# Sample rows of the dense products over TensorE's four column groups, summed by a second product

### What is the reference?

```python
D_MODEL = 1024; SEQ = 512; DEC_BATCH = 8; RET_HEADS = 4; RET_DK = 256; RET_DV = 512
def retention_mixer(h, pos, s0, w_in, w_out):
    proj = h @ w_in                                   # 1024 -> q 1024, k 1024, v 2048, g 2048
    ...
    q = rotary(q.reshape(B, S, RET_HEADS, RET_DK), pos)
    k = rotary(k.reshape(B, S, RET_HEADS, RET_DK), pos) * (RET_DK ** -0.5)
    ...
    o, s = retention_scan(q, k, v, s0)
    ...
    return (jax.nn.silu(g) * o) @ w_out, s

def ssm_mixer(h, h0_re, h0_im, w_in, ..., w_glu):
    u = (h @ w_in)                                    # 1024 -> 1024
    ...
    z = jax.nn.gelu(y.reshape(B, S, D)).astype(h.dtype)
    a, gt = jnp.split(z @ w_glu, 2, axis=-1)          # 1024 -> 2048
    return a * jax.nn.sigmoid(gt), hs_re[:, -1], hs_im[:, -1]
```

### What does the change do?

The 8 sample rows of a dense product are padded with zeros to 32 (`hT` grows by 24 columns). `sample_parts` gives each of four 32-column groups of TensorE two of the eight matmuls, so that a PSUM bank holds four partial sums on 128 partitions; ScalarE copies them to SBUF, and `sample_sum` adds them with one matmul against the selection matrix `sel`. The order of the groups in the heads, of the input products and of the gated unit changes so that a prompt tile stands between the two; the sample's value product moves ahead, so that the sample states start sooner, and rotation goes tile by tile. The parameter loads of the state-space layer share one semaphore. `sel` gets a place of its own, and `HEAD_LINKS` counts the longer chain of steps.

```diff
+NORM_TILES = [[0, 1, 2, 3, TP], LAST_FIRST, [0, 1, 2, 3, TP], [0, TP, 1, 2, 3], [0, 1, 2, 3, TP]]
 NORM_BANKS = [[4, 5, 6, 7], [4, 5, 6, 7], [6, 7], [4, 5, 6, 7]]
+
+PADDED = TP * P + 32
+HEAD_ORDER = [(0, 0), (0, TP), (0, 1), (0, 2), (1, TP), (0, 3), (1, 0), (1, 1), (1, 2), (1, 3), (2, 0), (2, TP),
+              (2, 1), (2, 2), (2, 3)]
+HEAD_PLACE = {group: n for n, group in enumerate(HEAD_ORDER)}
+PARTS_BEFORE = {0: 0, 3: 1, 10: 2}
+HEAD_GROUPS = 3 * TILES
+SSM_ORDER = [(0, 0), (0, 1), (0, 2), (0, 3), (1, 0), (0, TP), (1, 1), (1, TP), (1, 2), (1, 3)]
+PARTS_SSM = ADA_BLOCKS + 3 * HEADS
+PARTS_GLU = PARTS_SSM + 2
+GLU_ORDER = [0, TP, 1, 2, 3]
 
 SAMPLE_PARTS = {8: 0, 10: 1, 12: 2, 13: 3}
...
@@ -584,19 +607,23 @@
                                        cT0[half, k, 8 * c + q], start=(k == 0), stop=(k == 1))
             mm.then_inc(k_ps, 1)
 
-        def ssm_pe(pe, transposes, z_transposes, block_rows):
+        def ssm_pe(pe, transposes, z_transposes, block_rows, sample_parts, sample_sum):
 
             def inputs(n):
-                b, t, rows = n // TILES, n % TILES, ROWS[n % TILES]
-                if t == 0:
-                    pe.wait_ge(w_ld[b], 32 * ((W_SSM + b) // 2 + 1))
-                if b == 0:
+                b, t = SSM_ORDER[n]
+                if n == 0:
+                    pe.wait_ge(w_ld[0], 32 * (W_SSM // 2 + 1))
+                if n < TP:
                     pe.wait_ge(hT_done, 2 * TILES * 2 + 2 * t + 2)
                 if n >= 2:
                     pe.wait_ge(u_done, n - 1)
-                for c in range(KC):
-                    mm = pe.matmul(ps[0:rows, n % 2, :], hT[:, c, t * P:t * P + rows], block_rows(b)[:, c, :],
-                                   start=(c == 0), stop=(c == KC - 1))
+                if t == TP:
+                    pe.wait_ge(part_done, PARTS_SSM + b + 1)
+                    mm = sample_sum(4 + b, ssm_sums[:, b])
+                else:
+                    for c in range(KC):
+                        mm = pe.matmul(ps[:, t % 2, :], hT[:, c, t * P:(t + 1) * P], block_rows(b)[:, c, :],
+                                       start=(c == 0), stop=(c == KC - 1))
                 mm.then_inc(u_ps, 1)
 
             for i in range(TP - 1):
@@ -605,7 +632,12 @@
                 inputs(n)
             for i in range(TP - 1, TILES):
                 transposes(2, i)
-            for n in range(TP - 1, 2 * TILES):
+            inputs(TP - 1)
+            pe.wait_ge(hT_done, 2 * TILES * 3)
+            pe.wait_ge(w_ld[1], 32 * ((W_SSM + 1) // 2 + 1))
+            for b in range(2):
+                sample_parts(2 + b, block_rows(b))
+            for n in range(TP, 2 * TILES):
                 inputs(n)
             pe.wait_ge(u_done, 2 * TILES)
             pe.wait_ge(h2_ld, 32)
...
@@ -679,21 +711,25 @@
             z_transposes()
             pe.wait_ge(hT_done, 2 * TILES * 4)
             for n in range(2 * TILES):
-                j, i, t = n // TILES, n - TILES, LAST_FIRST[n % TILES]
-                rows = ROWS[t]
+                j, i, t = n // TILES, n - TILES, GLU_ORDER[n % TILES]
+                rows_of = [glu_late[b] if j else block_rows(b) for b in range(2)]
                 if n % TILES == 0:
                     for b in range(2):
                         if j == 0:
                             pe.wait_ge(w_ld[b], 32 * (W_GLU // 2 + 1))
                         else:
                             pe.wait_ge(t_ld[b], 16 * BL + 16)
+                        sample_parts(4 + b, rows_of[b])
                 if n >= 2:
                     pe.wait_ge(glu_done, n - 1)
                 for b in range(2):
-                    for c in range(KC):
-                        mm = pe.matmul(ps[0:rows, 2 * (n % 2) + b, :], hT[:, c, t * P:t * P + rows],
-                                       (glu_late[b] if j else block_rows(b))[:, c, :],
-                                       start=(c == 0), stop=(c == KC - 1))
+                    if t == TP:
+                        pe.wait_ge(part_done, PARTS_GLU + 2 * j + b + 1)
+                        mm = sample_sum(2 * (n % 2) + b, glu_sums[:, b])
+                    else:
+                        for c in range(KC):
+                            mm = pe.matmul(ps[:, 2 * (n % 2) + b, :], hT[:, c, t * P:(t + 1) * P], rows_of[b][:, c, :],
+                                           start=(c == 0), stop=(c == KC - 1))
                 mm.then_inc(glu_ps, 1)
                 if i >= 2:
                     transposes(3, i - 2)
...
+            def padding():
+
+                act.activation(hT[:, :, NTOK:PADDED], spread(zeros[:, 0:PADDED - NTOK], 1, KC), ACT.Copy)
+
             def z_transposed():
                 for n in range(2 * TILES):
                     t, half = n // 2, n % 2
...
@@ -1324,25 +1365,29 @@
             act.wait_ge(constv, 1)
             for i in range(TILES):
                 squares(0, i)
+            padding()
             for i in range(TILES):
                 transposed(0, i)
 
             def head_act(head):
 
                 act.wait_ge(y_done, head * 2 * TILES + 1)
-                for n in range(3 * TILES):
-                    j, t = n // TILES, (n - 1) % TILES
+                for n, (j, t) in enumerate(HEAD_ORDER):
                     rows = ROWS[t]
-                    act.wait_ge(proj_ps, head * 3 * TILES + n + 1)
-                    act.activation(proj[0:rows, t, j * BW:(j + 1) * BW], ps[0:rows, n % 2, :], ACT.Copy)\
+                    if n in PARTS_BEFORE:
+                        act.wait_ge(part_ps, head * 3 + PARTS_BEFORE[n] + 1)
+                        act.activation(head_sums, ps[:, 5, :], ACT.Copy).then_inc(part_done, 1)
+                    act.wait_ge(proj_ps, head * HEAD_GROUPS + n + 1)
+                    bank = 6 if t == TP else (TP * j + t) % 2
+                    act.activation(proj[0:rows, t, j * BW:(j + 1) * BW], ps[0:rows, bank, :], ACT.Copy)\
                        .then_inc(proj_done, 1)
-                    if n == TILES + 1:
+                    if (j, t) == (1, TP):
                         act.wait_ge(qk_ps, head * TILES + 1)
...
@@ -1530,6 +1575,18 @@
                     if n:
                         modulation_rows(n - 1)
 
+            def sample_parts(bank, rows):
+
+                for c in range(KC):
+                    j = c % 4
+                    mm = pe.matmul(ps[32 * j:32 * j + 32, bank, :], hT[:, c, TP * P:PADDED], rows[:, c, :],
+                                   start=(c < 4), stop=(c >= 4))
+                mm.then_inc(part_ps, 1)
+
+            def sample_sum(bank, sums):
+
+                return pe.matmul(ps[0:NS, bank, :], sel[:, 0:NS], sums, start=True, stop=True)
+
...
@@ -1547,23 +1604,28 @@
 
                 pe.wait_ge(y_done, head * 2 * TILES + 1)
 
-                def project(j, i):
-
-                    n, slot, t = j * TILES + i, j % 2, (i - 1) % TILES
-                    rows = ROWS[t]
-                    if i == 0:
-                        pe.wait_ge(w_ld[slot], head * 64 + 32 * (W_HEADS // 2 + j // 2 + 1))
+                def group(n):
+
+                    j, t = HEAD_ORDER[n]
+                    if n in PARTS_BEFORE:
+                        k = PARTS_BEFORE[n]
+                        pe.wait_ge(w_ld[k % 2], head * 64 + 32 * (W_HEADS // 2 + k // 2 + 1))
+                        if n == 0:
+                            pe.wait_ge(hT_done, 2 * TILES)
+                        sample_parts(5, block_rows(k % 2))
                     if n >= 2:
-                        pe.wait_ge(proj_done, head * 3 * TILES + n - 1)
+                        pe.wait_ge(proj_done, head * HEAD_GROUPS + n - 1)
+                    if t == TP:
+                        pe.wait_ge(part_done, head * 3 + ADA_BLOCKS + j + 1)
+                        mm = sample_sum(6, head_sums)
                     else:
-                        pe.wait_ge(hT_done, 2 * TILES)
-                    for c in range(KC):
-                        mm = pe.matmul(ps[0:rows, n % 2, :], hT[:, c, t * P:t * P + rows], block_rows(slot)[:, c, :],
-                                       start=(c == 0), stop=(c == KC - 1))
+                        for c in range(KC):
+                            mm = pe.matmul(ps[:, (TP * j + t) % 2, :], hT[:, c, t * P:(t + 1) * P], block_rows(j % 2)[:, c, :],
+                                           start=(c == 0), stop=(c == KC - 1))
                     mm.then_inc(proj_ps, 1)
 
                 def sample_query():
-                    pe.wait_ge(rot_done, head * 2 + 1)
...
 
-                for i in range(TILES):
-                    project(0, i)
-                project(1, 0)
-                project(1, 1)
+                for n in range(HEAD_PLACE[1, TP] + 1):
+                    group(n)
                 sample_query()
                 outer(0)
-                for b, (j, i) in enumerate(((1, 2), (1, 3), (1, 4), (2, 0), (2, 1), (2, 2), (2, 3), (2, 4))):
-                    project(j, i)
+                for b in range(NS):
```

(119 more changed lines are left out.)

### What does the profiler show before the change?

One profiled execution on the slowest core, in us unless ns is written; L12 is line 12 of the kernel. 1 busy time (PEld: TensorE's weight loads), 2 busy tenths in 40 slices (PEclk: granted clock), 3 DMA queues, 4 the chain that ended last, 5 costly groups with the idle time before them and its releaser, 6 DMA issues.

```text
span 4578.0 us, 31609 instructions
## 1 busy us (share of the span) xinstructions
PE 3664.5 (80%) x9682; PEld 1475.9 (32%) x9682; DVE 2423.0 (53%) x5842; ACT 683.7 (15%) x1660; POOL 2069.4 (45%) x2197
## 2 busy tenths in 40 slices
PE   5699999998877777777778947699677777877778
PEld 1233333334422222223223334345222222332223
DVE  3223132323876677677852246225866677778641
ACT  1111011011011111111111131111111111111112
POOL 0200001010577776776775200002677767777764
PEclk9799999998999999999999975799899999999999
DMA  9722213131899999999999441215999999999997
GB/s 306 255 103 74 96 55 138 41 106 51 298 406 409 409 409 396 402 409 386 409 407 396 155 77 22 102 51 180 372 409 409 409 400 409 400 404 393 409 405 268
DMA packets 413829, 1285.99 MB, mean 281 GB/s; under 512 B 59734, under 2 KB 83446, under 8 KB 412639
## 3 DMA queue, kind: packets, MB, share of 16 engines
q0 software_dynamic: 309312, 1126.31, 63.1%
q1 hardware_dynamic: 95864, 155.13, 10.7%
q10 hardware_dynamic: 8500, 2.70, 0.3%
HBM read 1255.20 MB, written 28.79 MB: 280 GB/s over the span
## 4 chain that ended last, share of the span: by engine, by line
PE 38%; DMA 21%; POOL 19%; DVE 11%; issue 8%; ACT 1%; SPq 1%; ACTq 0%; POOLq 0%; DVEq 0%
DMA arena<-in_peer_v_dram,arena 11%; POOL arena L1205 10%; PE ps L1561 9%; POOL w L1205 9%; PE ps L1729 9%; DMA w<-in_peer_u_dram,arena 8%; DVE arena L2091 3%; PE ps L1659 3%; PE ps L694 3%; PE ps L1709 3%; DVE w L2091 2%; DMA w<-in_w_ada_dram 2%; PE ps L598 2%; PE ps L675 1%; PE ps L1580 1%
## 5 line engine op out<-in xcount | busy, mean ns | idle before, releaser
L1729 PE MATMUL ps<-arena 128*128 128x512 f32 x4096 | 1999.7, 620 | 621.5 <-DMA arena<-in_peer_v_dram,arena 532.9
L2091 DVE CUSTOM_DVE_ANT_0 w<-w,ps 128x1024 f32<-128x1024 f32 x896 | 1089.6, 1217 | 699.3 <-DMA w<-in_peer_u_dram,arena 697.7
L1729 PEld LDWEIGHTS ps<-arena 128*128 128x128 f32 x4096 | 722.7, 192 | 1874.0 <-DMA arena<-in_peer_v_dram,arena 1168.1
L1205 POOL DMA_INDIRECT arena<-in_peer_v_dram,arena x1040 | 988.5, 950 | 470.8 <-PE ps L1729 242.3
L1205 POOL DMA_INDIRECT w<-in_peer_u_dram,arena x912 | 860.0, 943 | 281.2 <-issue 247.2
L1417 ACT ACTIVATE arena<-ident,arena 128x128 f32<-128x128 f32 x1024 | 393.8, 398 | 1598.3 <-PE ps L1729 1573.5
L1561 PE MATMUL ps<-w,hT 128*128 128x512 f32 (+1 forms) x960 | 429.6, 604 | 3.1 <-DVE arena L1912 2.7
L1167 POOL DMA_DIRECT2D out_dram<-arena x32 | 23.3, 729 | 608.5 <-DVE arena L1865 470.4
L1146 POOL TENSOR_TENSOR rstd<-var,mhalf 128x1 f32<-128x1 f32 x25 | 18.5, 753 | 587.7 <-DVE var L1768 587.7
L1709 PE MATMUL ps<-hT,w 128*128 128x512 f32 x512 | 279.7, 639 | 1.4 <-ACT arena L1382 1.4
L1561 PEld LDWEIGHTS ps<-w,hT 128*128 128x128 f32 (+1 forms) x960 | 161.5, 172 | 270.3 <-issue 268.7
(11 more groups left out here) (286 smaller groups left out, 2915.7 us busy)
## 6 DMA issues: line engine op xcount, KB each, us to landing
w<-in_w_ada_dram SPq DMA_DIRECT2D x48, 1024.0 KB, 7.5
w<-in_ret_w_in_dram SPq DMA_DIRECT2D x24, 1024.0 KB, 7.2
out_dram<-arena POOLq DMA_DIRECT2D x36, 512.0 KB, 3.3
arena<-in_peer_v_dram,arena POOLq DMA_INDIRECT x1040, 10.7
arena<-in_state_ret_dram POOLq DMA_DIRECT2D x32, 512.0 KB, 5.0
w<-in_peer_w_q_dram SPq DMA_DIRECT2D x16, 1024.0 KB, 7.3
w<-in_peer_u_dram,arena POOLq DMA_INDIRECT x912, 11.1
w<-in_ret_w_out_dram SPq DMA_DIRECT2D x8, 1024.0 KB, 6.0
```

Source lines behind the costliest of these rows:

```text
L1205: pool.indirect_dma_start(ring[:, slot, :], None, table, bass.IndirectOffsetOnAxis(ap=index, axis=0)).then_inc(landed_sem[slot], 16)
L1729: mm = pe.matmul(ps[:, bank + half, :], diag[:, n % DIAGS], v_ring[:, n % RING, half * BW:(half + 1) * BW], start=(n % NE == 0), stop=(n % ...
L2091: dve.tensor_tensor_reduce(row, row, h_ps, 1.0, 0.0, ALU.mult, ALU.add, acts[:, j % 2, s:s + 1]).then_inc(u_used, 1)
```

### How long did it take before?

| | before |
|---|---|
| time, median of 3 | 4577.08 us (4572.12 to 4577.54) |
| the profiled execution's own time | 4579.63 us |
| its span in the profile | 4578.0 us |
| TensorE (PE) busy | 3664.5 us, 80% |
| VectorE (DVE) busy | 2423.0 us, 53% |
| ScalarE (ACT) busy | 683.7 us, 15% |
| GpSimd (POOL) busy | 2069.4 us, 45% |
| dense products of the heads (L1561) | 429.6 us, 960 records |
| dense products of the state-space layer (L598 and two of L694) | 71.1 + 69.5 + 69.0 us, 480 records |

### What was predicted before the run?

TensorE was taken to set the pace where the change acts. Eighteen sample products at 4.2 us less each make 76 us, less 3 us for small costs, giving 4504 us, range 4488 to 4530.

### What happened to the run time?

The kernel now needs 1.4% less time.

| | before | after |
|---|---|---|
| time, median | 4574.85 us (4572.12 to 4577.54, 4 runs) | 4510.29 us (4504.45 to 4515.00, 4 runs) |
| ratio after/before | | 0.9858, 95% interval 0.9841 to 0.9875 |
| span of the profiled execution | 4578.0 us | 4502.9 us |
| TensorE busy | 3664.5 us | 3587.6 us |
| all 18 sample products | 18 at about 7.1 us | 37.2 us of parts and 18.1 us of sums |

The change is worth 65 us by the medians. The profiled execution after is the fastest of its four, and the one before lies above its median, so the two traces are 75 us apart; 5 us of that come before the first head, in a stage that waits for weight transfers and that the change hardly touches: in the five traces of kernels with the changed form of this stage it took 232.6, 235.7, 239.6, 240.5 and 241.5 us, so that a difference of 5 us there is no gain.

What follows compares the result with a forecast made beforehand.

Steps and rivals of the forecast that it cites:

- One sample product goes from 7.1 us to 1.9 + 1.0 us: Heads (12), state-space input (2), gated unit (4): each sample product saves 4.2 us of TensorE time, 76 us in all.
- ScalarE's copy of the parts is hidden: Heads and gated unit: the new 0.6 us copy hides behind a prompt product or product pair, so should cost nothing.
- All of it lies on the path: Heads wait for each other, the state load starts after the input products, the gated unit has no gaps: all savings count.
- The sample-state steps come earlier: Sample state updates: one step shrinks from about 11 us to 5, still fitting two 0.74 us VectorE updates and a 5 us load.
- 3 us for padding copies, hand-overs and small waits: Allowance of 3 us taken off the predicted saving for these small costs.
- The strongest way to the other side: Heads and state-space layer: clock a tenth lower returns some 100 us, about 4600 us; slower overall given 0.03.

### Why was the prediction right, and which term was mis-sized?

The time was forecast at 4504 us (4488 to 4530) and was 4510.3 us, from 4574.9 before; the gain was forecast at 73 us and was 65. The main cause of the gain is the one forecast: the sample products of eight rows cost TensorE as much as prompt products of 128 rows, and the column groups took that off. With the eight-row products put back in their old form and the new order kept, the kernel took 4588.7 us, against 4513.9 us for the changed kernel on the same chip: 75 us for 18 products.

- *One sample product goes from 7.1 us to 1.9 + 1.0 us, 4.2 us less, 18 times, 76 us.* Right. The timeline after shows 1.92 us for the eight matmuls over four groups and 1.02 us for the sum. Eight matmuls in 1.9 us instead of 7.1 is a factor of 3.7. The Trainium skill (TensorEngine Tiling (Array Packing), Theoretical Speedup) says up to four times for a dimension of at most 32, and the trace agrees. The Trainium skill (TensorEngine Tiling (Array Packing), Key Properties) says that a change of the tiling mode drains TensorE; in the timeline the next full-width product starts 1.85 us after the start of the eight narrow matmuls, without an idle entry, so if there is such a drain its price is within what is counted here as busy.
- *ScalarE's copy of the parts is hidden by the prompt product between parts and sum.* Right: 0.0 us of idle time before the sums. With the sum put right behind its parts in the heads, TensorE waited 8.9 us over 12 sums, and the kernel took 4526.5 us, 12.5 more than the changed kernel beside it.
- *All of it lies on the path.* Right: the state-space input gained 9.7 us (1.6 of them by the clock) with the 27 us wait for the state load unchanged behind it, and the gated unit 16.5 us.
- *The sample-state steps come earlier, one of them is short, and the updates and loads still fit.* Right as far as it goes; no step waits for an update or a load. What it left out is what else the place of the steps did. Before, a prompt product stood between the sample's value product and the first step, and the last step stood between the last product and the transposes: just where ScalarE needed time. With the steps early, the first of them waits for the copy of the sum made just before it (about 0.5 us in each head), and the last product is followed at once by transposes that wait for ScalarE (0.95 us in place of 0.25).
- *3 us for padding copies, hand-overs and small waits.* This is the term that was mis-sized: it left out what the new order itself costs. That was 14 us (7 to 16 by the interval), measured with the old sample products in it (4588.7 us against 4574.5 us for the kernel before). With only the state steps put back behind the later products, the kernel took 4501.8 us, 12 us less than the changed kernel beside it. In the traces of the changed kernel the heads took 10.3 and 12.7 us longer than with the late steps. 4.8 us of this are the two waits over four heads, and 4 to 6 us, worked out as half of the extra time at half the clock, are TensorE's clock: 63.1 and 67.1 us of the heads at half the clock in the two traces of the changed kernel, 54.5 us with the late steps and 51.6 us before.
- *The strongest way to the other side was that 32-column products lower the clock.* It did not happen. With narrow products and late steps the heads spent 54.5 us at the lower clock, 3 us more than before; with the old products in the new order they spent 59.2 us there. By these traces, one of each, most of the extra time goes with the order and not with the narrow products.

Not shown: that the two waits cause the extra time at the lower clock. Putting the steps back late took both waits away and moved the steps as well, and the slow stretches don't keep to the waits (last section). The new order with the old products is 14 us slower by the medians, while its profiled trace is 9 us longer than that of before, 7.6 of them in the heads; where the other runs lose the rest no trace shows. The two mixers were the same within 3 us.

### What carries over to other kernels?

A product with few stationary rows costs here as much as a full one (7.03 us against 7.13); with contraction pieces to spare, four column groups and one summing product make it 2.9 us in place of 7.1 here, if a full product stands between parts and sum. When such a change moves work to make room, look at what the moved work had been covering: here a product and a short step stood exactly where another engine needed a microsecond. Leave room for TensorE's clock when an order changes: the orders with 4.8 us of new waits also spent more time at the lower clock, which cost 4 to 6 us more in this pair of kernels, though no run shows the waits as its cause.

### What did the runs show of the hardware that was not expected?

TensorE was granted half the clock for short stretches in the middle of dense work, and a short wait ahead of them does not explain them. In the third head of the changed kernel the prompt product behind the 0.46 us wait of the first sample-state step took 8.83 us in place of 7.13, and the products behind the wait at the transposes 3.46 us in place of 1.88:

```profile
654.87 1.98 PE L1642 MATMUL ps<-arena 8*128 8x512 f32 x4 [0.46 <-ACT arena L1382]
656.77 8.83 PE L1623 MATMUL ps<-w,hT 128*128 128x512 f32 x16
...
754.20 1.13 PE L1674 MATMUL ps<-ident,arena 128*128 128x128 f32 x8 [0.95 <-ACT arena L1395]
756.11 0.86 PE L1684 MATMUL ps<-arena 128*128 128x128 f32 x4 [0.77 <-ACT arena L1395]
756.76 3.46 PE L1695 MATMUL ps<-arena 128*128 128x512 f32 x4
```

It is not the same in each head or each execution of one kernel: in the second head of this trace both ran at full speed behind the same waits. And the kernel before, which has no wait ahead of that step, shows the same 8.83 us there in three of its four heads; this is the second one:

```profile
495.05 0.29 PE L1569 MATMUL ps<-ident,arena 8*128 8x8 f32 x2
495.20 1.96 PE L1580 MATMUL ps<-arena 8*128 8x512 f32 x4
497.08 8.83 PE L1561 MATMUL ps<-w,hT 128*128 128x512 f32 x16
```

Behind the transposes the slow products stood only in kernels with the longer wait (two and three of four heads in the two traces of the changed kernel), but with the old products in the new order the same wait was there in all four heads and none was slow. With the state steps late neither place was slow in any head. What sets these stretches stays open.

The changed kernel's eight runs lie between 4504 and 4521 us. The traces show two things that differ between executions, the clock in the heads and the stage ahead of the first head (232.6 to 241.5 us); what each has to do with that spread was not measured.
